# Expert stage of a two-layer decoder trunk: a reordered expert turn, a scatter in two parts, packed weights and an earlier final norm

**Trace summary.** One profiled execution on the slowest core, in us unless ns is written; L12 is line 12 of the kernel. 1 busy time (PEld: TensorE's weight loads), 2 busy tenths in 40 slices (PEclk: granted clock), 3 DMA queues, 4 the chain that ended last, 5 costly groups with the idle time before them and its releaser, 6 DMA issues.

```text
span 1648.4 us, 21128 instructions
## 1 busy us (share of the span) xinstructions
PE 1567.4 (95%) x7128; PEld 1198.7 (73%) x7128; DVE 1254.6 (76%) x1544; ACT 1023.0 (62%) x1230; POOL 18.7 (1%) x47
## 2 busy tenths in 40 slices
PE   5997999999899779999999999999999999999994
PEld 4776788887677657777777777777777777777772
DVE  5665754545566579989988988988998998998994
ACT  3453444444345347777777777777776777777782
POOL 0010000000001000000000000000000000000000
PEclk9997999999899779999999999999999999999997
DMA  9441555556333139999999999998998998998980
GB/s 323 142 128 64 190 180 179 184 191 184 102 119 127 64 114 334 359 348 338 366 336 339 364 349 328 361 372 307 363 365 307 369 362 307 370 365 306 369 317 29
DMA packets 197585, 437.75 MB, mean 266 GB/s; under 512 B 10132, under 2 KB 26516, under 8 KB 197396
## 3 DMA queue, kind: packets, MB, share of 16 engines
q1 hardware_dynamic: 196516, 433.31, 74.3%
q0 software_dynamic: 1008, 3.67, 0.6%
HBM read 435.91 MB, written 1.05 MB: 265 GB/s over the span
## 4 chain that ended last, share of the span: by engine, by line
PE 92%; DVE 5%; issue 1%; ACT 1%; SPq 1%; DMA 0%; DVEq 0%; ACTq 0%
PE bank L1080 28%; PE bank L1082 27%; PE bank L1081 27%; PE bank L1316 2%; PE bank L1326 2%; PE bank L1243 2%; DVE w_lo L331 1%; DVE hid L786 1%; PE bank L1177 1%; PE bank L1164 1%; PE bank L1163 1%; PE bank L1195 0%; PE bank L1194 0%; PE bank L1066 0%; DVE hid L799 0%
## 5 line engine op out<-in xcount | busy, mean ns | idle before, releaser
L331 DVE TENSOR_TENSOR w_lo<-raw,w_hi 128x1024 fp32r<-128x1024 f32 x820 | 989.7, 1224 | 235.2 <-ACT w_hi L326 218.5
L326 ACT CAST w_hi<-raw 128x1024 fp32r<-128x1024 f32 x820 | 856.0, 1051 | 417.2 <-PE bank L1082 412.9
L1080 PE MATMUL bank<-w_hi,hT_hi 128*112 128x512 f32 (+1 forms) x1376 | 562.0, 408 | 6.8 <-DVE hT_lo L710 3.4
L1082 PE MATMUL bank<-w_hi,hT_lo 128*112 128x512 f32 (+1 forms) x1376 | 545.6, 396 | 0.0
L1081 PE MATMUL bank<-w_lo,hT_hi 128*112 128x512 f32 (+1 forms) x1376 | 545.1, 396 | 0.0
L1080 PEld LDWEIGHTS bank<-w_hi,hT_hi 128*112 128x112 f32 (+1 forms) x1376 | 249.0, 181 | 94.1 <-issue 17.3
L1082 PEld LDWEIGHTS bank<-w_hi,hT_lo 128*112 128x112 f32 (+1 forms) x1376 | 248.7, 181 | 73.2
L1081 PEld LDWEIGHTS bank<-w_lo,hT_hi 128*112 128x112 f32 (+1 forms) x1376 | 249.4, 181 | 67.1 <-issue 2.0
L1080 PE MATMUL bank<-w_hi,hidT_hi 128*112 128x512 f32 (+1 forms) x560 | 221.6, 396 | 4.1 <-DVE hidT_lo L916 4.1
L1082 PE MATMUL bank<-w_hi,hidT_lo 128*112 128x512 f32 (+1 forms) x560 | 221.5, 396 | 0.0
L1081 PE MATMUL bank<-w_lo,hidT_hi 128*112 128x512 f32 (+1 forms) x560 | 220.9, 394 | 0.0
(11 more groups left out here) (167 smaller groups left out, 718.7 us busy)
## 6 DMA issues: line engine op xcount, KB each, us to landing
raw<-in_l_we SPq DMA_DIRECT2D x336, 1024.0 KB, 5.1
raw<-in_l_w SPq DMA_DIRECT2D x42, 1024.0 KB, 5.1
raw<-in_l_w_in SPq DMA_DIRECT2D x32, 512.0 KB, 6.9
raw<-in_l_w_in SPq DMA_DIRECT2D x8, 1024.0 KB, 5.4
raw<-in_l_w_out SPq DMA_DIRECT2D x8, 1024.0 KB, 5.1
const<-in_const SPq DMA_DIRECT2D x1, 1168.5 KB, 9.0
x_res<-in_x SPq DMA_DIRECT2D x1, 1024.0 KB, 5.0
gain<-in_l_norm_mix POOLq DMA_DIRECT2D x2, 512.0 KB, 6.6
```

The costliest lines, as they stand in the source:

```text
L326: act.copy(w_hi[:, m % CUT_SLOTS, :], raw_half(m)).then_inc(hi_done, 1)
L331: dve.tensor_tensor(w_lo[:, m % CUT_SLOTS, :], raw_half(m), w_hi[:, m % CUT_SLOTS, :].bitcast(F32), ALU.subtract).then_inc(cut_done, 1)
L1080: pe.matmul(out, a_hi, hi, start=first, stop=False)
L1082: return pe.matmul(out, a_lo, hi, start=False, stop=last)
```

**Old kernel.**

- median of 3 (lowest, highest): 1648.9 us (1647.69, 1649.21)
- profiled execution, its span: 1650.17 us, 1648.4 us
- busy share PE, DVE, ACT: 95%, 76%, 62%
- chain that ended last: PE 92%, DVE 5%, issue 1%, ACT 1%, SPq 1%
- mean granted TensorE clock: 0.972 of full speed
- DMA: 437.75 MB in 197585 packets, 266 GB/s over the span

**Computes.**

```python
def swiglu(h, w1, w3, w2):
    return (jax.nn.silu(h @ w1) * (h @ w3)) @ w2

def moe_swiglu(h, w_router, we1, we3, we2):
    logits = x @ w_router
    top_val, top_idx = lax.top_k(logits, 2)
    gates = jax.nn.softmax(top_val, axis=-1)
    ...  # for each expert: rows of its tokens, then
        hid = jax.nn.silu(xb @ we1[e]) * (xb @ we3[e])
        return y.at[tok].add((hid @ we2[e]) * g[:, None])

def reference(x, ...):
    for i in range(2):
        x = x + hybrid_mixer(rmsnorm(x, norm_mix[i]), ...)
        h = rmsnorm(x, norm_ffn[i])
        x = x + (swiglu(h, ...) if i % 2 == 0 else moe_swiglu(h, ...))
    return rmsnorm(x, final_norm)
```

**Change tried.** The gates no longer go into the scatter matrix: `pick` alone is transposed, and the gate is multiplied in as the scattered rows are added to `x`. The scatter's operands are float32r, with y in a high and a low part. The turned gate values get bank 3 and two buffers, the transposes of the last group stand one tile earlier, and the gather of the next expert is split in two and stands at tiles 31 and 33. All weights are packed by the host into tiles that are contiguous in memory. The largest count is loaded ahead of the last expert; the final norm is shared between ScalarE and VectorE, and norm and store stand ahead of the branch.

```diff
-SCATTER_BANKS = (1, 3, 4, 5)
-SCATTER, SPREAD = 3, 21
+SCATTER_BANKS = (1, 4, 5, 1)
+LAST_BANKS = (1, 4, 5, 0)
+LAST_ORDER = (0, 2, 1, 3)
+SCATTER, SCATTER_REST, SPREAD = 3, 5, 21
+GATHER = (31, 33)
...
+HG_BEFORE_CUT = (2 * (down_tile(NG - 2)) + CUT_SLOTS, 2 * (down_tile(NG - 2)) + CUT_SLOTS + 2)
...
+        expert_hid_before_cut = {2 * (up_tile(g + 1) + 1 if g + 1 < NG else down_tile(g) - 1) + CUT_SLOTS: g
+                                 for g in range(NG)}
...
+        def turned_hid(t, tokens):
+            return bank[2 + t] if tokens == TT else bank[3]
...
-                    for j, (kind, g, half) in enumerate(ffn_order()):
-                        load(FFN0[1] + j, swiglu_src(kind, g, half, *ws), moe_trip(pass_no, e))
+                    for j in range(PER_FFN):
+                        load(FFN0[1] + j, a["l1_experts"][j, bass.ds(e, 1), :, :].rearrange("e p c -> (e p) c"),
+                             moe_trip(pass_no, e))
...
             experts(0)
             sp.wait_ge(counts_ready, 1)
             most = sp.value_load(counts[0:1, NE:NE + 1], min_val=0, max_val=S)
-            for pass_no in range(1, PASSES):
-                with sp.If(most > CAP * pass_no):
-                    experts(pass_no)
+            store(0)
+            with sp.If(most > CAP):
+                sp.wait_ge(out_stored, 32 * TT)
+                experts(1)
+                store(1)
...
-                    act.copy(y_sb[0:CAP, half * 512:(half + 1) * 512], bank[6 + half][0:CAP, :]).then_inc(y_copied, 1)
+                    act.copy(y_hi[0:CAP, half * 512:(half + 1) * 512], bank[6 + half][0:CAP, :]).then_inc(y_hi_done, 1)
...
+                for t in range(TT):
+                    act.wait_ge(scatter_added, 4 * (NE + 1) * (pass_no + 1) - (TT - 1 - t))
+                    act.activation(raw[:, 1, t * D:(t + 1) * D], x[:, t, :], ACT.Square, scale=D ** -0.5, accum_out=ss[:, t:t + 1]
+                                   ).then_inc(squares_done, 1)
...
-                        dve.tensor_tensor(xs, xs, bank[SCATTER_BANKS[item]][:, :], ALU.add).then_inc(scatter_added, 1)
+                        dve.scalar_tensor_tensor(out=xs, in0=bank[banks[item]][:, :], scalar=before_gate[t],
+                                                 in1=xs, op0=ALU.mult, op1=ALU.add).then_inc(scatter_added, 1)
+
+                def y_rest(i):
+                    for half in range(2):
+                        cols = slice(half * 512, (half + 1) * 512)
+                        dve.wait_ge(y_hi_done, 2 * i + 3 + half)
+                        dve.tensor_tensor(y_lo[0:CAP, cols], bank[6 + half][0:CAP, :], y_hi[0:CAP, cols].bitcast(F32), ALU.subtract
+                                          ).then_inc(y_done, 1)
...
                     if kind == "w3" and half == 0 and g:
-                        pe.wait_ge(hidT_done, count + tokens * g + per_trip(trip, NG))
+                        pe.wait_ge(hidT_done if tokens == TT else hid_done, count + tokens * g + per_trip(trip, NG))
...
-                    if j == down_tile(NG - 2) + 1:
+                    if j == down_tile(NG - 2) + (1 if tokens == TT else 0):
                         transpose_hid(NG - 1)
...
-                    pe.matmul(bank[SCATTER_BANKS[item]][:, :], spread[0:CAP, t * P:(t + 1) * P],
-                              y_sb[0:CAP, half * 512:(half + 1) * 512], start=True, stop=True).then_inc(scatter_done, 1)
+                    pe.wait_ge(y_done, 2 * i + 1 + half)
+                    for part in (y_hi, y_lo):
+                        ins = pe.matmul(bank[banks[item]][:, :], spread[0:CAP, t * P:(t + 1) * P],
+                                        part[0:CAP, half * 512:(half + 1) * 512], start=(part is y_hi), stop=(part is y_lo))
+                    ins.then_inc(scatter_done, 1)
...
-                    behind[down_tile(NG - 2) + 1] = next_gather
+                    for half in range(2):
+                        behind[GATHER[half]] = lambda half=half: gather(e + 1, (half,))
```

More of the change, by code:

```diff
@@ L189, in hybrid_trunk @@
         o += NE * TT * CAP
-        gated = work[:, o:o + TT * CAP].rearrange("p (t c) -> p t c", t=TT)
+        chosen = work[:, o:o + TT * CAP].rearrange("p (t c) -> p t c", t=TT)
         o += TT * CAP
-        spread = work[:, o:o + S]
+        expert_rows = work[0:2 * NE, o:o + S]
         o += S
-        y_sb = work[:, o:o + D]
+        spread = in_work("spread", o, [P, S])
+        o += S
+        y_hi = in_work("y_hi", o, [P, D])
+        o += D
+        y_lo = in_work("y_lo", o, [P, D])
         hg_hi = hT_hi[:, :, 0:CAP]
@@ L216, in hybrid_trunk @@
         mask = small[:, 240:256].rearrange("p (t e) -> p t e", t=TT)
-        gate = small[:, 256:272].rearrange("p (t e) -> p t e", t=TT)
+        gate_after = small[:, 320:320 + TT * (NE + 1)].rearrange("p (t e) -> p t e", t=TT)
+        gate = gate_after[:, :, 1:NE + 1]
         pos = small[:, 272:288].rearrange("p (t e) -> p t e", t=TT)
@@ L310, in raw_half @@
             return raw[:, n % RAW_SLOTS, (m % 2) * HALF_TILE:(m % 2 + 1) * HALF_TILE]
-        split_tiles = [n0 + 2 * beta + half for n0 in MIX0 for beta, (kind, _) in enumerate(BLOCKS) if kind == "qk"
-                       for half in range(2)]
         def transfers(n):
-            return n // RAW_SLOTS + 1 + sum(1 for i in split_tiles if i <= n and i % RAW_SLOTS == n % RAW_SLOTS)
+            return n // RAW_SLOTS + 1
         def cut_hi(act, m, trip=0):
@@ L370, in load @@
                     sp.wait_ge(cut_done, 2 * (n - RAW_SLOTS + 1) + per_trip(trip, 2 * PER_FFN))
[L371 to L395, removed]
+                sp.dma_start(raw[:, n % RAW_SLOTS, :], src).then_inc(tile_in[n % RAW_SLOTS], 16)
@@ L402, in _ @@
             for layer in range(2):
[L403 to L411, removed]
+                for i in range(MIX_TILES):
+                    load(MIX0[layer] + i, a[f"l{layer}_mix"][i])
@@ L418, in _, with store @@
                 if layer == 0:
-                    for j, (kind, g, half) in enumerate(ffn_order()):
-                        load(FFN0[0] + j, swiglu_src(kind, g, half, a["l0_w1"], a["l0_w3"], a["l0_w2"]))
+                    for j in range(PER_FFN):
+                        load(FFN0[0] + j, a["l0_ffn"][j])
             def experts(pass_no):
                 with sp.Fori(0, NE) as e:
-                    ws = [a[k][bass.ds(e, 1), :, :].rearrange("e r c -> (e r) c") for k in ("l1_we1", "l1_we3", "l1_we2")]
-                    for j, (kind, g, half) in enumerate(ffn_order()):
-                        load(FFN0[1] + j, swiglu_src(kind, g, half, *ws), moe_trip(pass_no, e))
+                    for j in range(PER_FFN):
+                        load(FFN0[1] + j, a["l1_experts"][j, bass.ds(e, 1), :, :].rearrange("e p c -> (e p) c"),
+                             moe_trip(pass_no, e))
+            def store(pass_no):
+                for t in range(TT):
+                    for half in range(2):
+                        cols = slice(half * WIDE, (half + 1) * WIDE)
+                        sp.wait_ge(out_by_dve if half else out_by_act, TT * pass_no + t + 1)
+                        sp.dma_start(out[0, t * P:(t + 1) * P, cols], final[:, t, cols]).then_inc(out_stored, 16)
             experts(0)
@@ L430, in _ @@
             most = sp.value_load(counts[0:1, NE:NE + 1], min_val=0, max_val=S)
-            for pass_no in range(1, PASSES):
-                with sp.If(most > CAP * pass_no):
-                    experts(pass_no)
+            store(0)
[3 more added lines that the diff above has]
+                store(1)
+                sp.wait_ge(out_stored, 64 * TT)
+                with sp.If(most > 2 * CAP):
+                    experts(2)
+                    store(2)
+                    sp.wait_ge(out_stored, 96 * TT)
                     sp.nop()
[L435 to L438, removed]
+                sp.nop()
+            sp.wait_ge(out_stored, 32 * TT)
         @block.gpsimd
@@ L571, in hid_hi @@
                     cols = CH * (P if tokens == TT else CAP)
-                    act.copy(hidT_hi[:, t, 0:cols], bank[2 + t][:, 0:cols]).then_inc(hidT_hi_done, 1)
+                    of = t if tokens == TT else count % 2
+                    act.copy(hidT_hi[:, of, 0:cols], turned_hid(t, tokens)[:, 0:cols]).then_inc(hidT_hi_done, 1)
             functions(EXP_AND_LN)
@@ L601, in _, with gathered_hi @@
             cut_hi(act, 2 * FFN0[1] + 6)
-            def gathered_hi(trip):
-                for half in range(2):
+            def gathered_hi(trip, which=(0, 1)):
+                for half in which:
                     act.wait_ge(gather_done, per_trip(trip, 2) + half + 1)
@@ L614, in expert @@
                 for m in range(CUT_SLOTS, 2 * PER_FFN + CUT_SLOTS):
[L615 to L618, removed]
+                    if m in expert_hid_before_cut:
+                        hid_hi(TT * NG + expert_hid_before_cut[m], trip, 1)
+                    if m in HG_BEFORE_CUT and not last:
```

(195 more changed lines are left out.)

42 lines of the change are left out of this document (26 added, 16 removed).

**Effect.** Faster: a run takes 1.6% less time than it did.

The changed kernel takes 1620.93 us (median of four, 1620.28 to 1621.75) against 1648.3 us before: 27.4 us less, a ratio of 0.9835 with a 95% interval of 0.9818 to 0.9852. The profiled execution took 1620.46 us, its span is 1618.7 us.

The account below looks back on a forecast made before the run. The prediction took TensorE's own work in the expert stage, and the tail behind it, to bound the kernel. It summed 1648.9 - 12 (scatter) - 4 (w3's wait) + 4 (new wait) - 11 (tail) = 1626 us, range 1616 to 1637.

Parts of the forecast that it names:

- TensorE sets the pace, not the transfers: Expert stage: TensorE is busy for all of a 124 us stretch, and none of its waits there ends with a transfer.
- Scatter, 12 us: Expert loop: eight float32r matmuls take about 1.9 us instead of 3.44 per scatter; eight scatters save 12 us.
- the low parts of y fit into VectorE's slack: Expert stage: the two extra low parts of y fit into VectorE's spare time, 14 us in a 124 us stretch.
- The wait of w3 for the turned gate values, 4 us: First product of w3: no longer waits, 0.23 instead of 0.32 us, six per expert in eight experts, 4 us gained.
- A new wait at the last group's transposes, 4 us: Last group's transposes, a tile earlier: wait for hidden values through VectorE, 0.5 us per expert, 4 us lost in all.
- the feared 4 us per expert: Reordered transposes: delayed VectorE makes TensorE wait 4 us or more per expert, total about 1658 us; chance of slower 0.02.
- Tail, 10 to 11 us: Kernel end: count loaded earlier and branches beside the store save nearly 8 us, cheaper scatter and shared norm 2 to 3.
- The cheaper last scatter and the shared norm: Kernel end: the cheaper last scatter and the norm shared between two engines give 2 to 3 us more.
- Packed weights, next to nothing: Expert stage: contiguous weights should move little, though the DMA engines' share is 0.96; no term in the sum.

**Why the prediction was right in direction and range, and where its sum fell short.**

**The main cause.** The kernel became 27.4 us shorter because TensorE, which sets the pace of the expert loop, was given shorter work, and because a wait at the end of the kernel was moved off the path. The largest part is the scatter in two float32r parts: with the scatter put back into one float32 part alone the kernel took 1632.77 instead of 1620.93 us, 11.8 us more. Next is the order of the tail: with the branches put back ahead of the norm and the store it took 1627.44 us, 6.5 more. With the turned gate values put back into the bank that w3 writes, 1625.43 us, 4.5 more; with the weights read in place, 1622.12 us, 1.2 more. That is 24.0 of 27.4 us by the medians; the last two are small against intervals of some 2.8 us to either side, and rest on the traces. What no run undid shows in the traces in two places. One is the end: from the last scatter on it takes 23.74 us in the kernel before and 19.7 us in the changed kernel with the branches put back. Of these 4.0 us, 0.9 lie in the last scatter and its additions, 0.8 between the last addition and the norm, where the load of the count stood, 1.0 in the norm, now on two engines, and 1.3 behind it, where the store now goes in four pieces instead of two. The other is the turn of the last expert, about 2 us (below). The medians also take in the start of the kernel, which came out some 1.8 us apart from one execution to the next (last section), so sums of medians and of stretches need not meet.

**The sum.** Forecast were 12 us less in the loop and 11 less behind it. The traces show 15.9 and 9.8, and 4.1 at the start, where nothing was forecast and where part of the difference belongs to the execution and not to the change. What the forecast missed of the change itself lies mostly in the loop.

**TensorE sets the pace, not the transfers.** Right. In the kernel before, TensorE waits only twice from the first scatter on, 1.3 us each, both times at the end of the last expert and both times for another engine (VectorE, ScalarE). The DMA engines' share was 0.96 in the loop. With strided weights in the changed kernel it was 0.98, and the stretch from the first to the last scatter took 987.3 us, against 987.6 with packed weights.

**Scatter, 12 us.** Right. One scatter went from 3.44 to 1.87 us; undoing it alone put 11.2 us back into the loop. That the low parts of y fit into VectorE's slack holds inside the loop; ahead of the last scatter one of them stands in the chain:

```profile
1603.88 0.70 DVE y_lo L1054
```

The Trainium skill (FP8 and Floating Point Precision, TensorE Precision Notes) says that a true float32 product makes four passes through the array. The trace comes near to it: four float32 matmuls take 3.44 us, 0.86 each, 3.7 times the 0.23 us of a float32r product of the same width. Two parts need two such products in place of one.

**The wait of w3 for the turned gate values, 4 us.** Right within what could be measured: 4.5 us by the medians, 2.6 in the traced execution.

**A new wait at the last group's transposes, 4 us.** This step failed in its size and in its net effect. It set a loss against the gain of w3 and so left the loop at 12 us; the loop became 15.9 us shorter. The wait itself exists, on VectorE's low parts as the forecast had it, but it stands at the next step and is smaller. The timeline of the changed kernel, the last group of an expert (start us, us, engine, line, operation; idle time before in brackets):

```profile
970.61 0.68 DVE L939 TENSOR_TENSOR hid<-hid,bank 112x512 f32<-112x512 f32 x1
...
972.15 0.39 PE L1138 MATMUL bank<-w_hi,hidT_lo 128*112 128x512 f32 x1
...
972.38 0.55 PE L1299 MATMUL bank<-const,hid 112*128 112x112 f32 x4
...
972.88 2.35 DVE L351 TENSOR_TENSOR w_lo<-raw,w_hi 128x1024 fp32r<-128x1024 f32 x2
...
975.15 0.62 DVE L948 TENSOR_TENSOR hidT_lo<-bank,hidT_hi 128x448 fp32r<-128x448 f32 x1
975.30 0.40 PE L1138 MATMUL bank<-w_hi,hidT_lo 128*112 128x512 f32 x1
...
975.90 0.48 PE L1136 MATMUL bank<-w_hi,hidT_hi 128*112 128x512 f32 x1 [0.20 <-DVE hidT_lo L948]
```

The hidden values were done at 970.61 + 0.68 = 971.29 us, so the transposes at 972.38 us did not wait, 0.23 us behind the product before them. The low part of what they turned did, behind two low parts of weights (2.35 us), and with it the first product of w2: it starts 0.60 us behind its predecessor instead of 0.23. That is 0.37 us per expert where 0.5 was estimated. It comes seven times, 2.6 us in all: the last expert, which gathers nothing for a next one, does not have it.

What the forecast left out is that the old order had a wait too, in the last expert. There no gather stands behind the transposes in the kernel before, and TensorE waits 1.3 us for the low part of what they turned. One tile earlier, in the changed kernel, products of w2 fill that time. TensorE's waits (what for: us in total, times, longest), the first two lines before, the last one changed, without the last scatter:

```profile
PE bank L1080 <- DVE hidT_lo L916: 1.3, 1, 1.3
PE bank L1326 <- ACT work L626: 1.3, 1, 1.3
...
PE bank L1136 <- DVE hidT_lo L948: 1.4, 7, 0.2
```

The account by turns, a turn being the stretch from one scatter to the next, shows what this is worth. Over the first seven turns the change gained 12.1 us, and undoing the scatter and putting the turned gate values back put 10.2 + 1.9 = 12.1 back: by this account the new wait of 2.6 us was made up for there by gains of the other rearrangements, which were not isolated. In the last turn the change gained 3.8 us, of which the two put back 1.0 + 0.7; of the other 2.1 the wait that is gone explains 1.3. VectorE, 112 of 124 us busy, did not fall behind, so the feared 4 us per expert did not come.

**Tail, 10 to 11 us.** Right in mechanism, a little too high: 9.8 us, of which 7.8 are the way from the last addition to the norm, now 0.02 us. The branches stood where the prediction had them: put back, they leave 7.0 us between the last addition and the norm. But moving them gave 5.7 us in the trace: with the branch beside the store, 3.7 us pass from the last issue of the store to the end, and 2.3 us with the branches ahead of it. What the store in four pieces saves, 1.3 us, is lost there again. The cheaper last scatter and the shared norm gave some 2 us, where 2 to 3 were forecast. The Trainium skill (Runtime: NRT & Kernel Launch, Instruction fetch mechanics) says that a taken branch to a target outside the small window of loaded instructions waits for a fetch. The trace agrees with a wait of that kind: with the branches put back, issue time of 2.91 and 3.95 us stands behind the two jumps over the passes that do not run, with nothing else to wait for, and meanwhile the two queues that load instructions moved seven packets (0.08 MB).

**Packed weights, next to nothing.** Right for the loop. About a microsecond was gained at the start: strided weights lengthen the pause ahead of the first product from 1.13 to 2.05 us. The first stretch of the two traces differs by 4.1 us, but most of that is not the layout (last section).

**What to carry to other kernels.**

Where one engine is busy throughout, count the time of its products: two in float32r parts (0.47 us) were cheaper here than one in float32 (0.86 us), even with the extra cut on VectorE, which had 14 of 124 us to spare. A branch over code that does not run cost VectorE 2.9 to 4.0 us each; with the work that ends the kernel put ahead of it, and the branch beside the last transfer, most of that went. A share of 0.96 on the DMA engines was no bound in this loop, where no wait of TensorE ended with a transfer. And when work is moved to an earlier place, look at the turns that differ from the rest: here the last turn gained most, because it had no other work to fill the old wait.

**What was not expected of the hardware.**

The first weight products, behind 16 transposes and a pause, run at two speeds. In the profiled execution of the kernel before they come 0.43 us apart, until about 26.6 us; that is 512 columns at 1.2 a nanosecond, the lower of TensorE's two levels (1.2 and 2.4 GHz), although the granted clock of that stretch stands at 1.00 in the profile. In the changed kernel they come 0.23 us apart from the start. It looked like an effect of the shorter pause (1.13 instead of 1.94 us). It is not: with the scatter put back, and with the branches put back, the kernel has the same loads, the same transposes and the same pause of 1.13 us up to there, and its first products were slow; with the bank of w3 put back they were fast. The first scatter came at 618.74 and 618.80 us in the two slow ones, and at 617.14 and 616.89 us in the fast ones, the changed kernel among them: some 1.8 us that come and go between executions. A difference of that size ahead of the first gather says nothing about a change made behind it. What decides which of the two happens was not tried.
